# Holding 112 token slots an expert instead of 128 in a mixture-of-experts stage, with an overflow loop of up to two rounds

## What was changed

`SLOTS` becomes 112. Every tile of the main path that has slots along the free dimension is now 112 wide (`main_upper`, `main_lower`, `hidden`, `sel` of the main path), and every one that has slots on partitions uses 112 of them (`act_buffer`, `ye_upper`, `ye_lower`, the turned `sel`). The loops, the order of the work, the loads and the semaphores of the main path stay. The general loop keeps 128 places a round; since 256 - 112 = 144 tokens can be left, it now runs `ROUNDS` = 2 rounds, with 128 subtracted from `posm` between them.

```
-SLOTS = 128
+SLOTS = 112
+ROUNDS = -(-(T - SLOTS) // P)
...
+        def main_upper(e):
+            return OTlr[:, e * 1024:e * 1024 + KT * SLOTS].rearrange("p (k n) -> p k n", k=KT)
+
+        def main_lower(e):
+            return Flr[:, e * 1024:e * 1024 + KT * SLOTS].rearrange("p (k n) -> p k n", k=KT)
...
         def act_buffer(q):
-            return work[:, (q % 2) * 512:(q % 2) * 512 + 512]
+            return work[0:SLOTS, (q % 2) * 512:(q % 2) * 512 + 512]
 
         def hidden(q, lower):
             o = 1024 + (2 if lower else 0) * 512 + (q % 2) * 512
-            return workr[:, o:o + 512]
+            return workr[:, o:o + 4 * SLOTS]
...
                 for m in range(4):
                     for t in range(2):
-                        last = mm(PS[job.b][:, m * P:(m + 1) * P], ztok[:, t, (4 * q + m) * P:(4 * q + m + 1) * P],
-                                  sel(e % 2)[:, t, :], t == 0, t == 1)
+                        last = mm(PS[job.b][:, m * SLOTS:(m + 1) * SLOTS], ztok[:, t, (4 * q + m) * P:(4 * q + m + 1) * P],
+                                  sel(e % 2)[:, t, 0:SLOTS], t == 0, t == 1)
...
-                    xu, xl = gathered_upper(e % 2), gathered_lower(e % 2)
+                    xu, xl = main_upper(e % 2), main_lower(e % 2)
...
-                                last = mm(PS[job.b][:, :], x[:, h * width + k, :], wu[:, k, o * CH:(o + 1) * CH],
+                                last = mm(PS[job.b][0:SLOTS, :], x[:, h * width + k, :], wu[:, k, o * CH:(o + 1) * CH],
                                           first and h == 0 and k == 0 and x is xu, False)
...
-                    last = pe.transpose(PS[job.b][:, m * P:(m + 1) * P], act_buffer(q)[:, m * P:(m + 1) * P], C("ident"))
+                    last = pe.transpose(PS[job.b][:, m * SLOTS:(m + 1) * SLOTS], act_buffer(q)[:, m * P:(m + 1) * P],
+                                        C("ident", SLOTS)[:, 0:SLOTS])
...
-                copy(hidden(q, 0), PS[job.b][:, :]).then_inc(hid_upper, 1)
+                copy(hidden(q, 0), PS[job.b][:, 0:4 * SLOTS]).then_inc(hid_upper, 1)
...
+                for n in range(ROUNDS):
+                    if n:
+                        more_step(ts(posm[:], posm[:], -float(P), ALU.add))
+                    with ve.Fori(n * NE // 2, (n + 1) * NE // 2) as i:
+                        pair(i, i - n * NE // 2)
```

More of the change, by code:

```diff
@@ L629, in plan_moe @@
                     j(("s", g, name[2]), 7)
-            M["j"] = dict(zip(names, loop_jobs(banks, order, NE // 2)))
-            cks = loop_chunks(ring, 42, NE // 2)
+            M["j"] = dict(zip(names, loop_jobs(banks, order, ROUNDS * NE // 2)))
+            cks = loop_chunks(ring, 42, ROUNDS * NE // 2)
             M["c"] = {}
@@ L964, in ye_upper @@
         def ye_upper(h):
-            return Flr[:, 4096 + h * CH:4096 + (h + 1) * CH]
+            return Flr[0:SLOTS, 4096 + h * CH:4096 + (h + 1) * CH]
         def ye_lower(h):
-            return Flr[:, 5632:6144] if h == 0 else aring0r[:, 3328:3840]
+            return Flr[0:SLOTS, 5632:6144] if h == 0 else aring0r[0:SLOTS, 3328:3840]
         spare = work[:, 2560:2816]
@@ L1112, in moe_loads @@
                     body(i, i)
+                for n in range(1, ROUNDS):
+                    with sp.Fori(n * NE // 2, (n + 1) * NE // 2) as i:
+                        body(i, i - n * NE // 2)
             gate = a["moe_gate_2"][0].rearrange("e (k p) n -> p k e n", p=P)
@@ L1936, in experts @@
                 ztok = V[:].rearrange("p (t n) -> p t n", t=2)
-                with pe.Fori(0, NE // 2) as i:
+                with pe.Fori(0, ROUNDS * NE // 2) as i:
                     for e in range(2):
@@ L2027, in turn_sel @@
                 for t in range(2):
-                    pe.transpose(PS[job.b][:, t * P:(t + 1) * P], sel(e % 2)[:, t, :], C("ident"))
+                    pe.transpose(PS[job.b][0:SLOTS, t * P:(t + 1) * P], sel(e % 2)[:, t, 0:SLOTS], C("ident"))
                 for t in range(2):
-                    last = mm(PS[job.b][:, T:T + 1], sel(e % 2)[:, t, :], pw[:, t, e:e + 1], t == 0, t == 1)
+                    last = mm(PS[job.b][0:SLOTS, T:T + 1], sel(e % 2)[:, t, 0:SLOTS], pw[:, t, e:e + 1], t == 0, t == 1)
                 fill(job, last)
@@ L2059, in products @@
                                 for k in range(width):
-                                    last = mm(PS[job.b][:, :], x[:, h * width + k, :], w[:, k, o * CH:(o + 1) * CH],
+                                    last = mm(PS[job.b][0:SLOTS, :], x[:, h * width + k, :], w[:, k, o * CH:(o + 1) * CH],
                                               False, w is wl and k == width - 1)
@@ L2073, in products @@
                             end = h == 1 and k == width - 1
-                            last = mm(PS[job.b][:, :], xu[:, h * width + k, :], wl[:, k, o * CH:(o + 1) * CH],
+                            last = mm(PS[job.b][0:SLOTS, :], xu[:, h * width + k, :], wl[:, k, o * CH:(o + 1) * CH],
                                       False, final and end)
@@ L2135, in _ @@
                 experts(moe2)
-                pe.wait_ge(over_done, KT)
+                pe.wait_ge(over_done, KT + ROUNDS - 1)
             idle_products(6, 2)
@@ L2646, in upper @@
                         copy(weight_upper(kind, 4 * q, 4), w3(c)[:, 4 * q:4 * q + 4, :]).then_inc(M["upper"], 1)
-                with act.Fori(0, NE // 2) as i:
+                with act.Fori(0, ROUNDS * NE // 2) as i:
                     upper("g", 0, i)
@@ L2694, in rows @@
                 job.filled(act)
-                copy(gathered_upper(e % 2)[:, 4 * q:4 * q + 4, :].rearrange("p k n -> p (k n)"),
-                     PS[job.b][:, :]).then_inc(rows_upper, 1)
+                copy(main_upper(e % 2)[:, 4 * q:4 * q + 4, :].rearrange("p k n -> p (k n)"),
+                     PS[job.b][:, 0:4 * SLOTS]).then_inc(rows_upper, 1)
             def turned_sel(e):
@@ L2708, in silu @@
                     mj["t", q - 2].filled(act)
-                act.activation(act_buffer(q), PS[job.b][:, :], ACT.Silu).then_inc(job.bank.free, 1)
+                act.activation(act_buffer(q), PS[job.b][0:SLOTS, :], ACT.Silu).then_inc(job.bank.free, 1)
             def hidden_upper(q):
@@ L2723, in results @@
                         mj["st", e].emptied(act)
-                    act.activation(ye_upper(h), PS[job.b][:, :], ACT.Identity,
-                                   scale=egate[:, e % 2:e % 2 + 1]).then_inc(ye_upper_made, 1)
+                    act.activation(ye_upper(h), PS[job.b][0:SLOTS, :], ACT.Identity,
+                                   scale=egate[0:SLOTS, e % 2:e % 2 + 1]).then_inc(ye_upper_made, 1)
             upper("g", 0)
@@ L3580, in _, with experts, pair @@
             ts(flag[:], over[:], SLOTS + 0.5, ALU.is_gt).then_inc(flag_ready, 1)
-            def experts(M):
+            def experts(M, more_step):
                 J_ = M["j"]
-                with ve.Fori(0, NE // 2) as i:
+                def pair(i, at):
                     for e in range(2):
                         for t in range(2):
-                            last = ts(sel(e)[:, t, :], R("slot"), posm[:, t, bass.ds(2 * i + e, 1)], ALU.is_equal)
+                            last = ts(sel(e)[:, t, :], R("slot"), posm[:, t, bass.ds(2 * at + e, 1)], ALU.is_equal)
                         last.then_inc(M["sel"], 1)
@@ L3590, in experts @@
                         for t in range(2):
-                            last = ts(wsel(e)[:, t, :], sel(e)[:, t, :], pw[:, t, bass.ds(2 * i + e, 1)], ALU.mult)
+                            last = ts(wsel(e)[:, t, :], sel(e)[:, t, :], pw[:, t, bass.ds(2 * at + e, 1)], ALU.mult)
                         last.then_inc(M["wsel"], 1)
@@ L3632, in experts @@
                     J_["s", 1, 3].emptied(ve, i)
+                for n in range(ROUNDS):
[3 more added lines that the diff above has]
+                        pair(i, i - n * NE // 2)
             def select(e):
                 for t in range(2):
-                    last = ts(sel(e % 2)[:, t, :], R("slot"), posm[:, t, e:e + 1], ALU.is_equal)
+                    last = ts(sel(e % 2)[:, t, 0:SLOTS], R("slot")[:, 0:SLOTS], posm[:, t, e:e + 1], ALU.is_equal)
                 last.then_inc(sel_made, 1)
@@ L3671, in hidden_lower @@
                 ve.wait_ge(hid_upper, q + 1)
-                tt(hidden(q, 1), PS[job.b][:, :], hidden(q, 0).bitcast(F32), ALU.subtract).then_inc(job.bank.free, 1)
+                tt(hidden(q, 1), PS[job.b][:, 0:4 * SLOTS], hidden(q, 0).bitcast(F32), ALU.subtract).then_inc(job.bank.free, 1)
             def scattered(e, q):
@@ L3749, in _ @@
                 over_step(ts(posm[:], posm[:], -float(SLOTS), ALU.add))
-                experts(moe2)
+                experts(moe2, over_step)
                 over_step(add_experts(range(KT)))
```

16 lines of the change are left out of this document (8 added, 8 removed).

## The program it belongs to

```
def moe_swiglu(h, router_w, wg, wu, wd):
    t = h.reshape(-1, shp[-1])                     # 256 tokens, 1024 features
    logits = (t @ router_w).astype(jnp.float32)
    top_v, top_i = lax.top_k(logits, TOP_K)        # TOP_K = 2
    gates = jax.nn.softmax(top_v, axis=-1)
    combine = ...                                  # 256 x 8, zero where an expert isn't chosen
    for e in range(N_EXPERTS):                     # 8
        out = out + combine[:, e:e + 1] * swiglu_2(t, wg[e], wu[e], wd[e])
```

## The kernel as it stood

| | us |
|---|---|
| median of three runs | 2286.06 |
| their range | 2285.22 to 2289.33 |
| the execution that was profiled | 2281.63 |
| its span, first to last instruction | 2279.8 |

### Profiler output for the unedited kernel

How to read it: one execution, slowest core, us unless ns; L and a number is a source line. 1 busy time by engine, 2 the same in 40 slices (tenths; PEclk the granted TensorE clock), 3 DMA queues, 4 the chain that set the end, 5 groups by cost and what they waited for, 6 DMA issues and landing times.

```text
span 2279.8 us, 31692 instructions
## 1 busy us (share of the span) xinstructions
PE 2211.0 (97%) x12975; PEld 1926.3 (84%) x12989; DVE 1849.2 (81%) x2337; ACT 1331.9 (58%) x1497; POOL 69.1 (3%) x103
## 2 busy tenths in 40 slices
PE   5999999999999999999999999999999999999997
PEld 3888999788999868999697888888888888888886
DVE  7967888854998667888765888888898888888897
ACT  3564443563443766433531877777777777776774
POOL 0000111000000000100000000000000000000000
PEclk8999999999999999999999999999999999999999
DMA  9845897733787615885544699999999999999991
GB/s 377 278 185 194 332 337 273 258 111 130 271 303 276 217 38 212 333 314 205 212 157 146 224 363 359 351 360 360 347 363 347 363 349 366 346 369 349 360 365 56
DMA packets 259038, 635.76 MB, mean 279 GB/s; under 512 B 9191, under 2 KB 21384, under 8 KB 258184
## 3 DMA queue, kind: packets, MB, share of 16 engines
q1 hardware_dynamic: 234376, 539.30, 64.7%
q0 software_dynamic: 24512, 94.38, 11.0%
HBM read 632.60 MB, written 1.05 MB: 278 GB/s over the span
## 4 chain that ended last, share of the span: by engine, by line
PE 83%; DVE 10%; DMA 4%; ACT 2%; issue 2%; SPq 1%; POOL 0%; ACTq 0%; DVEq 0%
PE ps L1167 80%; DVE wring_rounded L2779 3%; DMA aring<-in_ada_rows 3%; DVE aring L2806 2%; PE ps L2086 1%; DMA wring<-in_sp_w_in 1%; PE ps L1331 1%; DVE work L2779 1%; DVE OT L2803 1%; DVE X L2786 1%; SPq L997 0%; PE ps L1306 0%; DVE H L2779 0%; DVE work_rounded L2779 0%; DVE X L2779 0%
## 5 line engine op out<-in xcount | busy, mean ns | idle before, releaser
L2779 DVE TENSOR_TENSOR wring_rounded<-wring,scr_rounded 128x2048 fp32r<-128x2048 f32 (+1 forms) x314 | 568.4, 1838 | 79.0 <-ACT scr_rounded L2144 78.9
L2144 ACT ACTIVATE scr_rounded<-wring 128x2048 fp32r<-128x2048 f32 (+1 forms) x314 | 479.9, 1553 | 192.5 <-PE ps L1167 129.5
L1167 PE MATMUL ps<-wring_rounded,OT_rounded 128*128 128x512 f32 (+1 forms) x1184 | 317.1, 393 | 4.1 <-ACT OT_rounded L2151 2.0
L1167 PEld LDWEIGHTS ps<-wring_rounded,OT_rounded 128*128 128x128 f32 x1184 | 221.9, 189 | 50.1 <-ACT wring_rounded L2144 4.2
L2806 DVE CUSTOM_DVE_ANT_0 aring<-aring,F,vec 128x1024 f32<-128x1024 f32 x152 | 188.0, 1280 | 33.8 <-DMA aring<-in_ada_rows 33.0
L2779 DVE TENSOR_TENSOR wring_rounded<-wring,H_rounded 128x2048 fp32r<-128x2048 f32 (+1 forms) x85 | 193.2, 2273 | 26.6 <-ACT H_rounded L2144 26.5
L2779 DVE TENSOR_TENSOR wring_rounded<-wring,aring_rounded 128x2048 fp32r<-128x2048 f32 x84 | 192.2, 2288 | 16.2 <-ACT aring_rounded L2144 16.2
L2144 ACT ACTIVATE H_rounded<-wring 128x2048 fp32r<-128x2048 f32 (+1 forms) x85 | 162.3, 1910 | 61.1 <-issue 39.6
L2144 ACT ACTIVATE aring_rounded<-wring 128x2048 fp32r<-128x2048 f32 x84 | 161.2, 1919 | 58.1 <-PE ps L1167 58.1
L1167 PE MATMUL ps<-work_rounded,F_rounded 128*128 128x256 f32 x1056 | 169.8, 283 | 0.0
L1167 PE MATMUL ps<-V_rounded,wring_rounded 128*128 128x256 f32 x1056 | 161.2, 284 | 3.4 <-DVE wring_rounded L2779 3.4
(11 more groups left out here) (340 smaller groups left out, 3756.6 us busy)
## 6 DMA issues: line engine op xcount, KB each, us to landing
wring<-in_moe_gate SPq DMA_DIRECT2D x56, 2048.0 KB, 8.2
wring<-in_moe_up SPq DMA_DIRECT2D x56, 2048.0 KB, 8.7
wring<-in_moe_down SPq DMA_DIRECT2D x56, 2048.0 KB, 8.0
aring<-in_ada_rows POOLq DMA_DIRECT2D x88, 1024.0 KB, 7.9
wring<-in_ffn_w_gate SPq DMA_DIRECT2D x10, 2048.0 KB, 9.2
wring<-in_ffn_w_up SPq DMA_DIRECT2D x10, 2048.0 KB, 13.4
wring<-in_ffn_w_down SPq DMA_DIRECT2D x10, 2048.0 KB, 9.8
wring<-in_diff_w_in SPq DMA_DIRECT2D x6, 2048.0 KB, 15.2
```

Source lines behind the costliest of these rows:

```text
L1167: return pe.matmul(dst, lhsT, rhs, start=start, stop=stop, **kw)
L2144: return act.activation(dst, src, ACT.Copy, **kw)
L2779: return ve.tensor_tensor(dst, x, y, op)
```

## Expected

TensorE's own product stream was taken to bound the expert stage. Products +18.5 and transposes -3.1 summed to +15.4 us, giving 2301.5 us on the median (+0.7%), with an 8-in-10 range of 2275 to 2310.

## On the chip

Change in run time: +0.44%.

The changed kernel takes 2295.49 us (median of 8 runs, 2293.44 to 2298.27) against 2285.84 us (2285.22 to 2291.05) for the kernel before beside it. The ratio is 1.0044, 95% interval 1.0035 to 1.0053: 9.65 us slower, where 15.4 was forecast. The sign and the range held. The largest term was sized too high, and one of the two causes behind it stood nowhere in the prediction.

The account below looks back on a forecast made before the run.

Parts of the forecast that it names:

- What bounds the kernel: Expert stage: TensorE's own stream sets the pace; transfers, ACT and DVE follow; one ns of spacing is worth 4.03 us.
- The products: The expert stage's 4032 products: spacing rises from 227.4 to 232 ns with 112 stationary columns, +18.5 us.
- The row with 96 columns in the earlier stage: Eight products with 512 moving columns at 232.5 ns, taken as the upper bound: +5.1 ns, +20.6 us.
- A special arrangement that 128 columns reach: Product stream: the settled spacing comes after some ten products at 128 columns; 96 did not reach it in sixteen.
- Don't fall back to one value: Timeline after the change: product spacings would wander around 232 ns without settling at one value.
- The rule of the Trainium skill: Loading the next stationary operand shouldn't show in product spacing, so products would change by 0 us; the prediction doubted it.
- The transposes: 56 groups of four, identity shrinking from 128 to 112 columns: 13.6 ns each, 3.1 us saved in all.
- Gathers, turned selections, ACT, DVE, loads, general loop: Remaining parts of the kernel, all taken as nothing; gathers keep their spacing because their 128-column load sets it.
- Worth nothing as such: Products' stationary loads: shortening from 188 to some 175 ns gains nothing, since they already end within the previous product.
- B: Rival: products' excess over streaming shrinks with the columns; -9.4 us, 2276.7 us; decided by mean spacing under 227.0 ns; 0.28.
- C: Rival: stationary columns don't show in product spacing, only transposes gain; -3.1 us, 2283.0 us; 0.17 with the spacings beside it.
- D: Rival: the overflow flag is raised and the general loop's two rounds run; over 4100 us; 0.02 with anything unnamed that slows.

Follow-up runs that it names:

- e3: The changed kernel with 96 slots instead of 112, packed 384 bytes apart, the flag's limit left at 128: 2299.72 us.
- e2: The kernel before, 128 columns, with stationary operands read 448 instead of 512 bytes apart, so that they overlap: 2297.86 us.
- e1: The changed kernel, 112 columns, with stationary operands left 512 bytes apart as before: 2289.13 us, ratio 1.0018 to the kernel before.
- e7: The kernel before, 128 columns 512 bytes apart, with every start but a tile's last 64 bytes further: 2308.92 us.
- e9: The kernel before, 128 columns, with every start but a tile's last 128 bytes further: 2305.1 us.
- e10: The kernel before, 128 columns, with every start but a tile's last 256 bytes further: 2285.24 us, beside 2285.35 for the kernel before.
- e4: The kernel before, 128 slots in every product, with only the transposes moving 112 columns: 2281.77 us, ratio 0.998.
- e8: The changed kernel with flag, rounds and 112-wide transposes, but products loading 128 columns at 512 bytes: 2284.64 us beside 2285.41, ratio 0.9993.
- e5: The changed kernel with 96 slots, operands 512 bytes apart, the flag's limit at 128: 2288.94 us.
- e6: The changed kernel with 64 slots, operands 512 bytes apart, the flag's limit at 128: 2304.25 us.

## Review

### Why the prediction was right, and where its size was off

*What bounds the kernel.* Right. From 1250 to 2200 us no wait of PE is longer than 1.2 us in any of these runs, and the time of the stage follows PE's own stream.

*The products: the mis-sized term.* The prediction put the spacing at 232 ns and so the term at +18.5 us; measured are 230.5 ns on the mean and +10.45. The ordinary spacings, 3953 of the 4032, rose from 227.5 to 230.5 ns, +11.7 us; the 78 first products after a transpose or another kind of product came down by 13 ns each, -1.0; the last gap gives the other -0.2. The prediction saw that 112 lies halfway between 96 and 128 and yet gave it the value of 96. Halfway between 227.4 and 232.5 is 230.0, which is what 112 packed columns settle at.

But the runs also forbid taking that as a law: left in place, 128, 112, 96 and 64 columns settle at 226.7, 229.0, 230.0 and 230.0 ns, which is no line, and packing adds 1.0 at 112 and 3.3 at 96, while 448 bytes between starts add 3.3 at 128. The row with 96 columns in the earlier stage told rightly what 96 packed columns cost here (232.5, e3 the same); what it could not tell was that two causes were in it, for in the kernel those operands too lie 384 bytes apart. The prediction put all of it down to the number of columns and had no term for the starts, though its change moved them, and e2 gives the whole of the products' loss without one column fewer. That the row fitted is partly luck: it was packed as the change is. The other ground, that the unsettled spacing at 128 columns is nearly the same number, has no part in it: 96 columns settle too.

*"A special arrangement that 128 columns reach."* Right, and sharper than it was put: of what was tried, only 128 columns with starts in the old places, or 256 bytes from them, reach the low value; e1 takes away the one, e2, e7 and e9 the other, and e10 restores it. "Don't fall back to one value" was right of the single starts, but they do settle, into a cycle.

*The rule of the Trainium skill.* The prediction set the rule of the Trainium skill, "TensorE: Matmul & The Clock Gate", section "Step-by-step: what each phase is for", that loading the next operand takes no read bandwidth from the running product, against the rows. By what the prediction drew from it, that the load should not show in the spacing, e7 should have stood where before does. It stands 5.4 ns a product higher, with loads equally long. So that conclusion does not hold in this stream; whether it is read bandwidth that the load takes, no run shows.

*The transposes.* -3.1 forecast, -2.16 measured (-2.1 in e4 and e8 as well). They stand 95.9 ns apart, where 95 was predicted, instead of 108.5, but only three of the four in a group gain: from the fourth to the next product it is 28 ns at either width. 168 x 12.6 ns = 2.1 us.

*Gathers, turned selections, ACT, DVE, loads, general loop: nothing.* Right. The first 32 gathers take 3.63 us, as in the earlier trace rows (rows of the timeline, after):

```profile
1270.38 3.80 PE L1177 MATMUL ps<-F,V 128*128 128x112 f32 x32 [0.52 <-DVE F L2793]
...
1274.01 0.38 PE L2038 MATMUL ps<-con,F 128*112 128x128 f32 x2
```

Their moving operand shrank by an eighth and their spacing did not, so the moving operand does not set it; that their load, still of 128 columns, does, fits this but was not tested by itself. The loads of the products fell from 188 to 174 ns, about the 175 forecast (groups by line and form, after):

```profile
L1177 PEld LDWEIGHTS ps<-scr_rounded,F_rounded 128*112 128x112 f32 x448 | 78.1, 174 | 24.9
```

"Worth nothing as such" missed a little. The first product after the four transposes is followed by the next in 315 ns before, 302 after and 287 in e5, with loads of 188, 175 and 162 ns: there a shorter load shows in full. The width of the transposes isn't the cause, for e4, with transposes of 112 and loads of 128, has 315 too. That is the 1.0 us above.

*The rivals.* B fell: its excess, which shrinks with the columns, was taken from products with 256 moving columns; with 512, e1, e5 and e6 stand higher than 128 columns even where the operands lie well, and the mean spacing that decides it, 227.0, was reached in no run with fewer columns. C fell with e1: the columns do show, +2.3 ns settled. Its -3.1 us describes e4 and e8 instead, where 128 columns are loaded: their stages are 2.4 and 2.7 us shorter than before. D did not arise.

*What stays open.* Why the chip does this. The runs show that the number of columns and the start both act, that a shift of 64 or 128 bytes costs alike and one of 256 nothing, and that the time goes into the spacing and not into the load. They don't show where a load and a running product meet. Nor do they part the columns loaded from the rows that a product writes, which are the same number in every run. A count of the operands that start well does not give the numbers either: with 448 bytes two of eight starts lie a multiple of 256 bytes from the tile's first, with 384 four of eight, and yet packing costs more at 96 columns than at 112. It was not tried whether a start moved along with 112 or 96 columns could bring them to 226.7.

### What to carry to other kernels

When a stream of products is bound by TensorE, read the spacing of single starts, and treat the width of the stationary operand and the place where it starts as two separate causes. Shrinking it to 112 columns cost 0.2% here, the transposes' gain counted, and packing the smaller operands another 0.3%; where fewer rows are wanted, shrink what streams (the identity of a transpose, 12.6 ns each) and leave the stationary operands 128 wide in their places. e4 and e8 do that, and gain 0.1% in the stage. e4, at 0.998 of before, serves only inputs with at most 112 tokens an expert; e8 keeps the flag and the rounds that others need, and its 0.9993 (0.9984 to 1.0002) is not to be told from no change.

### What the runs showed of the hardware that had not been expected

- The start of a stationary operand changes the spacing of products whose shapes and loads are equal: 227.5 ns on the mean at shifts of 0 and 256 bytes, 232.9 at 64 and 128 (four-byte rounded operands, 128 columns loaded, 512 moving).
- Fewer stationary columns, with the starts in place, make that spacing longer: 226.7, 229.0, 230.0 and 230.0 ns at 128, 112, 96 and 64, though the load gets shorter (188 ns at 128, 174 at 112).
- With 64 places, stops appear where products meet transposes: the last four products take 1.01 us for 0.92, and four transposes of 64 rows and 64 moving columns take 0.39 us to the next product where four of 96 and 96 take 0.28.
- Behind the transposes a load shows that is hidden elsewhere: from the first product to the second it is 315, 302 and 287 ns at 128, 112 and 96 columns, with loads of 188, 175 and 162 ns.
